# Narrow expert jobs: 1024 gate and up columns swept at once in four banks, side columns next, down projection last

**Profile.** One profiled execution on the slowest core, in us unless ns is written; L12 is line 12 of the kernel. 1 busy time (PEld: TensorE's weight loads), 2 busy tenths in 40 slices (PEclk: granted clock), 3 DMA queues, 4 the chain that ended last, 5 costly groups with the idle time before them and its releaser, 6 DMA issues.

```text
span 1064.4 us, 15079 instructions
## 1 busy us (share of the span) xinstructions
PE 1012.7 (95%) x5506; PEld 870.6 (82%) x5506; DVE 601.5 (57%) x816; ACT 454.3 (43%) x603; POOL 72.1 (7%) x138
## 2 busy tenths in 40 slices
PE   5999999999999999999999799999999999999973
PEld 4887887888888888888889699999887888888762
DVE  5586666253444434343437650100788989888876
ACT  5535455243242222222134300101777777777733
POOL 2200000000000101000000030000000000000230
PEclk9999999999999999999999999999999999999987
DMA  8021321535462737355326667895999999999992
GB/s 283 2 79 41 119 61 67 170 100 157 134 181 93 212 99 220 99 188 145 111 78 218 237 229 216 268 335 186 368 359 388 359 393 367 367 395 366 391 334 99
DMA packets 150155, 226.55 MB, mean 213 GB/s; under 512 B 16676, under 2 KB 97572, under 8 KB 150112
## 3 DMA queue, kind: packets, MB, share of 16 engines
q1 hardware_dynamic: 138464, 187.98, 52.9%
q0 software_dynamic: 10832, 37.44, 9.9%
q10 hardware_dynamic: 816, 0.54, 0.2%
HBM read 196.92 MB, written 29.02 MB: 212 GB/s over the span
## 4 chain that ended last, share of the span: by engine, by line
PE 86%; DVE 7%; DMA 3%; ACT 2%; issue 1%; POOLq 0%; SPq 0%; ACTq 0%; DVEq 0%
PE bank L1191 22%; PE bank L1193 22%; PE bank L1192 22%; PE bank L1595 7%; PE bank L1619 4%; DMA u_raw<-in_moe_w_down 2%; PE bank L1363 1%; PE bank L1574 1%; PE bank L1203 1%; PE bank L1343 1%; PE bank L1354 1%; PE bank L1500 1%; DVE w_lo L1772 1%; DVE u_lo L2251 1%; DMA scratch<-in_rope_freq 1%
## 5 line engine op out<-in xcount | busy, mean ns | idle before, releaser
L2251 DVE TENSOR_TENSOR u_lo<-u_raw,u_hi 128x2048 fp32r<-128x2048 f32 (+1 forms) x108 | 217.6, 2046 | 11.8 <-ACT u_hi L1063 11.4
L1063 ACT CAST u_hi<-u_raw 128x2048 fp32r<-128x2048 f32 (+1 forms) x108 | 184.9, 1722 | 73.1 <-DMA u_raw<-in_moe_w_up 39.5
L1191 PE MATMUL bank<-big_hi,w_lo 128*128 128x512 f32 (+2 forms) x352 | 134.4, 382 | 0.0
L1193 PE MATMUL bank<-big_hi,w_hi 128*128 128x512 f32 (+2 forms) x352 | 134.2, 381 | 0.0
L1192 PE MATMUL bank<-big_lo,w_hi 128*128 128x512 f32 (+2 forms) x352 | 134.2, 381 | 0.0
L1772 DVE TENSOR_TENSOR w_lo<-stage_own,w_hi 128x1024 fp32r<-128x1024 f32 (+1 forms) x91 | 105.4, 1203 | 12.9 <-ACT w_hi L817 12.8
L1191 PE MATMUL bank<-u_hi,nx_lo 128*128 128x512 f32 (+1 forms) x288 | 106.5, 370 | 0.0
L1005 ACT ACTIVATE scratch<-bank 128x512 f32<-128x512 f32 x21 | 12.6, 598 | 218.8 <-PE bank L1193 218.8
L1193 PE MATMUL bank<-u_hi,nx_hi 128*128 128x512 f32 (+1 forms) x288 | 104.5, 363 | 0.0
L1192 PE MATMUL bank<-u_lo,nx_hi 128*128 128x512 f32 (+1 forms) x288 | 104.5, 363 | 0.0
L2029 DVE TENSOR_TENSOR scratch<-scratch,bank 128x512 f32<-128x512 f32 x21 | 14.4, 688 | 151.6 <-ACT scratch L1005 151.6
(11 more groups left out here) (338 smaller groups left out, 1691.2 us busy)
## 6 DMA issues: line engine op xcount, KB each, us to landing
u_raw<-in_moe_w_gate SPq DMA_DIRECT2D x68, 512.0 KB, 7.5
u_raw<-in_moe_w_up SPq DMA_DIRECT2D x68, 512.0 KB, 8.8
u_raw<-in_moe_w_down SPq DMA_DIRECT2D x64, 512.0 KB, 7.6
stage_own<-in_ffn_w_gate SPq DMA_DIRECT2D x21, 512.0 KB, 5.8
stage_own<-in_ffn_w_up SPq DMA_DIRECT2D x21, 512.0 KB, 7.2
stage_own<-in_ffn_w_down SPq DMA_DIRECT2D x21, 512.0 KB, 4.4
xbuf<-scratch POOLq DMA_DIRECT2D x21, 496.0 KB, 6.3
u_raw<-in_moe_w_down SPq DMA_DIRECT2D x8, 1024.0 KB, 8.6
```

The costliest lines, as they stand in the source:

```text
L1063: s.copy(u_hi[u % HIS][0:rows, 0:size], u_raw[u % RAWS][0:rows, 0:size]).then_inc(n_hi, 1)
L1191: t_.matmul(dst, st_lo, mv_hi, start=start, stop=False, skip_group_check=check)
L1193: return t_.matmul(dst, st_hi, mv_hi, start=False, stop=stop, skip_group_check=check)
L2251: v.tensor_tensor(u_lo[u % RAWS][0:rows, 0:size], u_raw[u % RAWS][0:rows, 0:size], u_hi[u % HIS][0:rows, 0:size], ALU.subtract).then_inc(n ...
```

**Starting point.**

| | before |
|---|---|
| median of 3 runs, us | 1071.08 |
| lowest to highest, us | 1069.39 to 1073.98 |
| profiled execution: time, us | 1066.29 |
| profiled execution: span, us | 1064.4 |
| granted TensorE clock, mean (share of full) | 0.987 |
| PE busy | 1012.7 us, 95% |
| DVE busy | 601.5 us, 57% |
| ACT busy | 454.3 us, 43% |
| hardware DMA queue q1 | 187.98 MB in 138464 packets |

**Computes.**

```python
def swiglu(h, w_gate, w_up, w_down):
    return (jax.nn.silu(h @ w_gate) * (h @ w_up)) @ w_down

def moe_swiglu(h, router, w_gate, w_up, w_down):
    ...
    logits = (xf @ router).astype(jnp.float32)
    top_v, top_i = lax.top_k(logits, TOP_K)          # 2 of 8 experts for each token
    gates = jax.nn.softmax(top_v, axis=-1)
    ...
    def expert_block(args):
        xblk, e = args
        return swiglu(xblk, w_gate[e], w_up[e], w_down[e])   # 1024 -> 1344 -> 1024
    yb = lax.map(expert_block, (xb, block_e)).reshape(P, D)
    y = jnp.zeros((N, D), h.dtype).at[buf_tok].add(yb * buf_gate[:, None].astype(yb.dtype))
    return y.reshape(B, S, D)
```

**Patch.** Units 0 to 7 of a narrow job now hold one row tile each: 1024 gate columns and 1024 up columns of 128 rows, in runs of 4096 bytes where they were two row tiles of 512 columns in runs of 2048 bytes. They are added up in banks 0 to 3. For row tiles 6 and 7 the first 512 columns of both are done first, and the first SiLU is released by a semaphore of its own then. Units 8 to 11 are the 320 side columns, in banks 6 and 7, and units 12 to 17 are the down projection. The transposes go to banks that have come free (0, 2, 0), those of the next job's tokens to banks 1 and 3. ScalarE's and VectorE's lists are written in a new order, in the loop and in the last job; in the last job the additions `add_y` are spread differently, the fourth after `add_slots`.

```diff
 NU = 18
 RAWS = 9
 HIS = 6
-GU_END = (4, 8, 14)
-GU_AT = (0, 4, 10)
-DN_AT = (8, 14, 16)
+SIDE_AT = KD
+DN_AT = (12, 14, 16)
 
 ROUND = 1.5 * 2.0 ** 23
 TWO_PI = (6.28125, 0.00193500518798828125, 2 * np.pi - 6.28125 - 0.00193500518798828125)
...
 
+        gate_bank = (0, 2, 6)
+        turn_bank = (0, 2, 0)
+        x_bank = (1, 3)
+
...
                 return FTAIL, UNIT
-            return P, 4 * NCOL[2] if GU_AT[2] <= at < GU_END[2] else 2 * UNIT
+            return P, 4 * NCOL[2] if SIDE_AT <= at < DN_AT[0] else 2 * UNIT
 
         xbuf = nc.dram_tensor("xbuf", (XROWS, D), F32, kind="Internal").ap()
         ybuf = nc.dram_tensor("ybuf", (JMAX * C, D), F32, kind="Internal").ap()
...
@@ -597,15 +601,17 @@
                 else:
                     sp.wait_ge(n_used, n * NU + (u + 1))
                 raw, sem_ = u_raw[u % RAWS], n_landed[u % RAWS]
+                if at < SIDE_AT:
+                    for q, m in enumerate((m_gate, m_up)):
+                        sp.dma_start(raw[:, q * UNIT:(q + 1) * UNIT],
+                                     m[bass.ds(e, 1), :, at, 0:UNIT].rearrange("o p n -> p (o n)")).then_inc(sem_, 16)
+                elif at < DN_AT[0]:
+                    k, w = 2 * (at - SIDE_AT), NCOL[2]
+                    for q, m in enumerate((m_gate, m_up)):
+                        sp.dma_start(raw[:, 2 * w * q:2 * w * q + 2 * w].rearrange("p (k n) -> p k n", k=2),
+                                     m[bass.ds(e, 1), :, k:k + 2, UNIT:FE].rearrange("o p k n -> p (o k) n")).then_inc(sem_, 16)
                 for f in range(3):
-                    w = NCOL[f]
-                    if GU_AT[f] <= at < GU_END[f]:
-                        k = 2 * (at - GU_AT[f])
-                        for q, m in enumerate((m_gate, m_up)):
-                            sp.dma_start(raw[:, 2 * w * q:2 * w * q + 2 * w].rearrange("p (k n) -> p k n", k=2),
-                                         m[bass.ds(e, 1), :, k:k + 2, 512 * f:512 * f + w].rearrange("o p k n -> p (o k) n")
-                                         ).then_inc(sem_, 16)
-                    elif at == NU - 1 and f == 2:
...
@@ -1119,42 +1125,44 @@
 
                 def silu(f):
 
-                    act.wait_ge(n_used, used + GU_END[f])
+                    if f == 0:
+                        act.wait_ge(n_first_done, n + 1)
+                    else:
+                        act.wait_ge(n_used, used + (SIDE_AT if f == 1 else DN_AT[0]))
                     act.wait_ge(n_prod, n * 3 + (f + 1))
-                    s.activation(na_silu[:, 0:NCOL[f]], bank[2 * (f % 2)][:, 0:NCOL[f]], ACT.Silu).then_inc(n_silu, 1)
+                    s.activation(na_silu[:, 0:NCOL[f]], bank[gate_bank[f]][:, 0:NCOL[f]], ACT.Silu).then_inc(n_silu, 1)
 
                 def act_hi_out(f):
                     act.wait_ge(n_turned, n * 3 + (f + 1))
+                    turned_in = bank[turn_bank[f]]
                     if f < 2:
-                        s.copy(na_hi[f][:, :, :], bank[6][:, :].rearrange("p (c n) -> p c n", c=4)).then_inc(n_act_hi, 1)
+                        s.copy(na_hi[f][:, :, :], turned_in[:, :].rearrange("p (c n) -> p c n", c=4)).then_inc(n_act_hi, 1)
                     else:
-                        s.copy(na_hi[0][:, 0:2, :], bank[6][:, 0:2 * P].rearrange("p (c n) -> p c n", c=2))
-                        s.copy(na_hi[0][0:FTAIL, 2, :], bank[6][0:FTAIL, 2 * P:3 * P]).then_inc(n_act_hi, 1)
-
-                for u in (5, 6, 7, 8):
+                        s.copy(na_hi[0][:, 0:2, :], turned_in[:, 0:2 * P].rearrange("p (c n) -> p c n", c=2))
+                        s.copy(na_hi[0][0:FTAIL, 2, :], turned_in[0:FTAIL, 2 * P:3 * P]).then_inc(n_act_hi, 1)
+
+                for u in range(5, 11):
                     unit_hi(u, n)
                 silu(0)
-                for u in (9, 10):
+                unit_hi(11, n)
+                silu(1)
+                for u in (12, 13):
                     unit_hi(u, n)
                 act_hi_out(0)
-                for u in (11, 12):
+                for u in (14, 15):
                     unit_hi(u, n)
-                silu(1)
-                for u in (13, 14, 15):
-                    unit_hi(u, n)
+                silu(2)
+                unit_hi(16, n)
                 act_hi_out(1)
-                for u in (16, 17):
-                    unit_hi(u, n)
+                unit_hi(17, n)
                 if final:
-                    silu(2)
                     s.activation(warm[:, 0:1], eps_t[:, 0:1], ACT.Sqrt)
                     act_hi_out(2)
                     return
                 unit_hi(18, n)
-                silu(2)
                 act.wait_ge(n_x_turned, n + 1)
                 for b in range(2):
...
@@ -1676,29 +1684,37 @@
             narrow = pe.value_load(table[0:1, NJ + 2:NJ + 3], min_val=1, max_val=JMAX)
 
             def narrow_job(n, final=False):
-                def gate_and_up(f, j):
-
-                    u, w = GU_AT[f] + j, NCOL[f]
+                def columns(k, c):
+
+                    hi, lo = (m[:, :].rearrange("p (q n) -> p q n", q=2) for m in (u_hi[k % HIS], u_lo[k % RAWS]))
+                    at = slice(512 * c, 512 * c + 512)
+                    for q in range(2):
+                        last = mm3(bank[2 * c + q][:, :], nx_hi[:, k, :], nx_lo[:, k, :], hi[:, q, at], lo[:, q, at],
+                                   k == 0, k == KD - 1)
+                    return last
+
+                def side(j):
+
+                    u, w = SIDE_AT + j, NCOL[2]
                     pe.wait_ge(n_lo, n * NU + (u + 1))
                     hi, lo = (m[:, 0:4 * w].rearrange("p (q k n) -> p q k n", q=2, k=2) for m in (u_hi[u % HIS], u_lo[u % RAWS]))
                     for kk in range(2):
                         k = 2 * j + kk
                         for q in range(2):
-                            last = mm3(bank[2 * (f % 2) + q][:, 0:w], nx_hi[:, k, :], nx_lo[:, k, :], hi[:, q, kk, :], lo[:, q, kk, :],
+                            last = mm3(bank[6 + q][:, 0:w], nx_hi[:, k, :], nx_lo[:, k, :], hi[:, q, kk, :], lo[:, q, kk, :],
                                        k == 0, k == KD - 1)
                     last.then_inc(n_used, 1)
 
                 def turn(f):
 
                     pe.wait_ge(n_prod, n * 3 + (f + 2))
-                    if f:
-                        pe.wait_ge(n_act_lo, n * 3 + f)
-                    else:
-                        pe.wait_ge(n_y_right, n + 1)
+                    if f == 2:
+                        pe.wait_ge(n_act_lo, n * 3 + 1)
+                    dst = bank[turn_bank[f]]
                     for c in range(4 if f < 2 else 2):
-                        last = t_.transpose(bank[6][:, c * P:(c + 1) * P], na_nat[:, c * P:(c + 1) * P], ident[:, :])
+                        last = t_.transpose(dst[:, c * P:(c + 1) * P], na_nat[:, c * P:(c + 1) * P], ident[:, :])
                     if f == 2:
-                        last = t_.transpose(bank[6][0:FTAIL, 2 * P:3 * P], na_nat[:, 2 * P:2 * P + FTAIL], ident[:, :])
+                        last = t_.transpose(dst[0:FTAIL, 2 * P:3 * P], na_nat[:, 2 * P:2 * P + FTAIL], ident[:, :])
                     last.then_inc(n_turned, 1)
 
                 def down_pair(f, j):
...
@@ -1720,27 +1736,33 @@
                     pe.wait_ge(n_x_landed, n * 16 + 16)
                     pe.wait_ge(n_prod, n * 3 + 3)
                     for k in range(KD):
-                        last = t_.transpose(bank[2 + k // 4][:, k % 4 * P:k % 4 * P + P], n_x[:, k * P:(k + 1) * P], ident[:, :])
+                        last = t_.transpose(bank[x_bank[k // 4]][:, k % 4 * P:k % 4 * P + P], n_x[:, k * P:(k + 1) * P], ident[:, :])
                     last.then_inc(n_x_turned, 1)
 
                 pe.wait_ge(n_x_lo, n + 1)
-                for j in range(4):
-                    gate_and_up(0, j)
-                for j in range(4):
-                    if j == 2:
-                        turn(0)
-                    gate_and_up(1, j)
+                pe.wait_ge(slots_known, 1)
+                for k in range(KD - 2):
+                    pe.wait_ge(n_lo, n * NU + (k + 1))
+                    columns(k, 0)
+                    columns(k, 1).then_inc(n_used, 1)
+                pe.wait_ge(n_lo, n * NU + KD)
+                columns(KD - 2, 0)
+                columns(KD - 1, 0).then_inc(n_first_done, 1)
+                for k in (KD - 2, KD - 1):
+                    columns(k, 1).then_inc(n_used, 1)
+                pe.wait_ge(n_y_right, n + 1)
+                side(0)
+                side(1)
+                turn(0)
+                side(2)
+                side(3)
                 pe.wait_ge(n_act_lo, n * 3 + 1)
                 pe.wait_ge(n_y_left, n + 1)
-                for j in range(2):
-                    down_pair(0, j)
-                gate_and_up(2, 0)
+                down_pair(0, 0)
                 turn(1)
-                gate_and_up(2, 1)
+                down_pair(0, 1)
```

(72 more changed lines are left out.)

**Estimate beforehand.** It took each loop job as a TensorE chain with VectorE close behind. Five jobs at about 3.7 us, 18.5 us, less 3 us in the last job, gave +15.5 us: 1086 us, range 1072 to 1094.

**Effect.** Run time went up by 1.7%.

| | before | after |
|---|---|---|
| median of 6 runs each, us | 1072.05 | 1089.87 |
| lowest to highest, us | 1069.39 to 1073.98 | 1087.95 to 1093.77 |
| time after over before, 95% interval | | 1.017, 1.0148 to 1.0192 |

The change costs 17.8 us at the medians.

A forecast was written before the change was run, and what follows sets the result against it.

The forecast's parts named there:

- The size in the loop: Loop jobs: TensorE, its own work unchanged, waits about 3.7 us in each of five jobs, 18.5 us.
- the delay of the third `na_lo`: Loop jobs, VectorE: third `na_lo` 4.7 us later, less 1 us for short idle times in the old order: about 3.7 us.
- The first product: Loop jobs: VectorE, in order, stands still from its ninth residue to this product, which comes 5.4 us later.
- the stretch from it to the third `na_lo`: Loop jobs, VectorE: seven full and two side residues instead of six and four, 0.7 us less.
- Late first SiLU: Loop jobs, ScalarE: first SiLU waits for 84 matmuls, 19.3 us into the job instead of 13.9 us.
- Longer packets buy little: Gate and up transfers in the loop: packets double in length, but TensorE hardly waits for weights, so little gain.
- The last job: Last job: transfers run ahead, product 2 and late additions stand better in VectorE's queue; 3 us off.

**Why the prediction held, and where its steps missed.**

**The main cause.** The kernel got slower by 17.8 us, 15.8 of them in the loop, because the new order of VectorE's and ScalarE's lists makes TensorE wait in each loop job for the residues of its activations (`na_lo`). Swept over 1024 columns, gate and up end together at the end of the eighth unit, so their products, transposes and residues all fall into the second half of the job, where VectorE, some 41 us busy of 49.80, has no time to spare. With three edits to the two lists in the loop jobs (side residues 10 and 11 ahead of the first product, unit 12 rounded ahead of the second SiLU, the third `na_lo` ahead of the residue of unit 19), and layout, packets, banks and TensorE's order left as changed, the kernel took 1073.13 us, 1.0003 of the time before (0.9989 to 1.0017).

**The size in the loop: right mechanism, somewhat too large.** The prediction put 3.7 us on each of five jobs, 18.5 us. Jobs grew by 3.23 us, from 46.57 to 49.80, and the loop by 15.8 us. The term in it that ran high was the delay of the third `na_lo`, for which TensorE waits ahead of the last down projection: forecast 3.7 us, measured 3.3 us (ready 45.1 us into the job instead of 41.8). The first product came 5.6 us later, where 5.4 was reckoned, and the stretch from it to the third `na_lo` shrank by 2.3 us (27.4 to 25.1), where 1.7 was reckoned.

**Late first SiLU: the right figure, the wrong gate.** The prediction reckoned that 84 matmuls must end before the first SiLU, 19.3 us into the job; it started at 19.45. VectorE did stand still ahead of the first product, for 6.08 us (behind the residue of its tenth unit, not the ninth). But the prediction said that all behind comes late because of that product, and this step failed: with 2.9 us of residues moved into the gap, and unit 11 rounded earlier to allow it, unit 12 still started 24.6 us into the job and jobs still took 49.80 us. The gate is the second SiLU, which waits until TensorE has used all eight units (22.2 us) and has the rounding of unit 12 behind it in ScalarE's list; the first product's path ended 1.02 us before it. So the two gates nearly tie, and opening one alone gains little. The Trainium skill, page "TensorE: Matmul & The Clock Gate", section "Architectural detail: the array is 16× 32×32, not 1× 128×128", states that ScalarE and VectorE take their queues strictly in order; the trace agrees: VectorE stood still ahead of the first product with later work ready, as unit 10, whose residue comes next in its list, had been rounded 4.9 us before that product began.

**The end of the list counts as much as its middle.** The prediction counted the residues between the first product and the third `na_lo`, and among them that of unit 19, which only the next job needs. With that one residue moved behind the third `na_lo` the kernel took 1078.87 us, 11.0 us less than the changed kernel, and jobs took 47.97 us instead of 49.80.

**Longer packets buy little: right.** The DMA queue spent 565 us on 126176 packets where it had spent 563 us on 138464, for the same 187.98 MB; in four more kernels with the longer packets it spent 553 to 564 us. The Trainium skill, page "DMA: Bandwidth & Descriptors", section "Specifications", puts the smallest transfer at line rate at 512 bytes; 2048 and 4096 bytes are both above it, and the traces agree so far: no saving shows beyond that spread. And with the lists put right, jobs with the longer packets took 46.44 us, against 46.57 before, with no wait of TensorE on the activations left in the loop.

**The last job: wrong in sign.** The prediction took 3 us off, since transfers would run ahead, and the third product and the late additions would stand better in VectorE's list. The last job took 79.7 us in the changed kernel's trace instead of 73.9, and 74.7 to 75.5 us in three other kernels that had the same last job. The step that failed is the additions. All of them stood ahead of the third `na_lo`; now `add_slots` and the fourth `add_y`, 5.1 us of VectorE, stand between it and the last norms, for which the end waits. In those three kernels the third `na_lo` began 51.3 to 52.1 us into the last job, against 55.2 before: the 3 us that the prediction hoped for were won up to there (about 1 us of them because `add_slots` no longer stood ahead of it), and lost behind it. No run moves the additions alone, so their part is read from the traces and not shown by a run.

In the changed kernel's own trace the third `na_lo` began 56.3 us into the last job, as the second had moved behind unit 16 in both lists, the unit whose transfer took 20.77 us beside the gathers, and TensorE waited 9.88 us for it. With the second `na_lo` and the third product put ahead of unit 16 that wait was 3.82 us, the last job took 73.2 us, and the kernel 1086.3 us. Still, TensorE's waits in the last job don't explain why it became longer than before: two of them made 12.4 us (2.52 and 9.88), where two had made 12.6 us before (6.41 and 6.14).

**Luck in the sum.** The loop's term ran some 2.7 us high (18.5 against 15.8), the last job's 3.8 to 8.8 us low (3 us less forecast, 0.8 to 5.8 us more measured). The errors partly cancel, so the sum (15.5 forecast, 17.8 measured) came out nearer than its parts.

**What stays open.** In the changed kernel's trace the narrow jobs began 6.1 us later than in the one before, and in the four experiments 3 to 6 us later, and 5.2 us of the 6.1 stand already ahead of the first narrow job: VectorE's residue of its tokens began at 755.70 us instead of 750.54. The kernel with the lists put right began 4.9 us later too, yet its median equals that of before, and the profiled execution of before (1066.29 us) lies below all its timed runs, 5.8 us under their median: the early start is likely that one execution's, and its cause stays open. Nor is the share of each edit in the loop known: moving the side residues (with unit 11 rounded earlier) gave 1.4 us by itself, hardly beyond the spread, moving the residue of unit 19 gave 11.0 us, and rounding unit 12 ahead of the second SiLU was only run with both.

**What to carry to other kernels.**

When the order of a sweep is changed, write down for each in-order engine at which moment each entry of its list can start, and look for the entry that holds up others: the longest idle time in the trace need not be the one that sets the restart, and filling it may only move the wait. Put what the bottleneck engine waits for next ahead of what only the next iteration needs. Where the traffic grows heavy near the end, let nothing on the critical path stand behind a transfer that it doesn't need, and count what stands between the last wait and the end.

**What the runs showed of the hardware that was not expected.**

After the wait of 9.88 us in the last job, TensorE's matmuls of 512 columns started 0.43 us apart; in the loop they start 0.23 us apart. The granted clock was 0.50 in that stretch, the 1.2 GHz level of its two, here over the following 5 us:

```profile
1062.00:1067.00 5.00, 5.00 (x12) 3.94 (x13) 3.83 (x4) 0.00 (x0) 0.00 (x0) 0.50 0.00 0
```

So the wait cost more than its length: 12 matmuls at 0.2 us more each, 2.4 us. The kernel before paid this too: behind its wait of 6.41 us the matmuls also started 0.43 us apart, some eight of them, and so they did behind its wait of 6.14 us. So this price is hardly part of what the change cost.

```profile
1032.33 0.79 PE L1191 MATMUL bank<-u_hi,na_lo 128*128 128x512 f32 x1 [6.41 <-DVE na_lo L2327]
1032.91 0.63 PE L1192 MATMUL bank<-u_lo,na_hi 128*128 128x512 f32 x1
1033.34 0.63 PE L1193 MATMUL bank<-u_hi,na_hi 128*128 128x512 f32 x1
```

The wait of 3.82 us in the kernel with the last job's list changed cost clock as well: the first matmul behind it took 0.49 us, as behind the short waits of the loop, and not 0.79 as behind those of 9.88 and 6.41 us, but the mean granted clock of the next 4.52 us was 0.62.

```profile
1053.48:1058.00 4.52, 4.52 (x13) 3.51 (x14) 1.67 (x2) 3.32 (x3) 0.00 (x0) 0.62 0.43 152
```
